# Eight value groups move from the delta levels into the last attention steps, and the modulation pieces are spread wider

### What is the reference?

```python
mod = silu(c) @ w_mod + b_mod                       # six rows of 1024: shift, scale and gate, twice
proj = modulate(x, sh1, sc1) @ w_in                 # one projection, split between two head groups
# forget attention ("fox"), 8 heads x 64
s = einsum('bqhd,bkhd->bhqk', q, k) * 64 ** -0.5 + Fq - Fk   # F: running sum of log forget gates
o_fox = softmax(masked s) @ v                       # prompt: over its 512 tokens
#   running sequences: k, v = 16 cached pages of 128 rows, found by the page table, and the new row
# gated delta rule, 8 heads x 64
o_gdn, S = gated_delta(q, k, v, g, beta, s0)        # a triangular solve for each chunk
x = x + g1 * (concat(o_gdn, o_fox) @ w_out)
# PEER: for each token and head the 16 best of 16384 experts, by two sets of 128 sub-keys
act = gelu(einsum('thkd,td->thk', peer_u[eidx], h2)) * gate
x = x + g2 * einsum('thk,thkd->td', act, peer_v[eidx])
y = rms(x) * final_norm_w
```

### Which lines change?

`value_turn` gives the step in which a value group is read. Before, groups 0 to 15 were read in steps 10 to 25, and groups 16 to 31 in the levels (four in the first, then two in each). After, groups 0 to 23 are read in steps 10 to 33, one in each, and groups 24 to 31 in the levels (two in the first, then one in each). Buffer 1 now serves until group 23, and buffer 3, which lies over the prompt's keys, takes its place from group 24 on (`buffer_of` counts the 32 key groups first). VectorE's wait before it writes the delta batch moves with it. The modulation pieces run in steps 1, 4, 8, ... 28 in place of 1, 4, 7, ... 22, and the loads and stores that SyncE ties to them move too. Work and bytes are the same.

```diff
-            return (0, 1 if m < 48 else 3, 2)[m % 3]
+            return (0, 1 if m < 56 else 3, 2)[m % 3]
...
-        MOD_AT = (1, 4, 7, 10, 13, 16, 19, 22)
+        MOD_AT = (1, 4, 8, 12, 16, 20, 24, 28)
...
         def value_turn(n):
 
-            return 10 + n if n < 16 else FOX_STEPS + (max(0, (n - 16) // 2 - 1) if LATE == 1 else (n - 16) * 7 * LATE // 16)
+            return 10 + n if n < 24 else FOX_STEPS + max(0, n - 25)
...
             dve.wait_ge(S("decays"), 3)
-            values_read(dve, 15)
+            values_read(dve, 23)
...
                 for n in range(32):
-                    if max(0, value_turn(n) - (3 if n < 16 else 2)) == z:
+                    if max(0, value_turn(n) - (3 if n < 24 else 2)) == z:
                         value_pages(n)
```

### Where does the old version spend its time?

How to read it: one execution, slowest core, us unless ns; L and a number is a source line. 1 busy time by engine, 2 the same in 40 slices (tenths; PEclk the granted TensorE clock), 3 DMA queues, 4 the chain that set the end, 5 groups by cost and what they waited for, 6 DMA issues and landing times. The chain is left out here.

```text
span 1994.1 us, 30897 instructions
## 1 busy us (share of the span) xinstructions
PE 1460.6 (73%) x10644; PEld 814.0 (41%) x10644; DVE 1331.6 (67%) x3076; ACT 661.5 (33%) x1990; POOL 796.6 (40%) x581
## 2 busy tenths in 40 slices
PE   6999988888967885666698576659866775665444
PEld 4445446665654551443365144335533441111001
DVE  4347666645488875766987576688767668776754
ACT  2211123122134442324354233345433343332322
POOL 0177651203024552344445234444424444444432
PEclk9998998989987997787699778879977885556555
DMA  7387758967869999999999999999999999999996
GB/s 313 121 299 251 240 181 269 334 214 223 313 243 411 421 422 422 419 421 421 401 420 421 422 416 422 421 393 419 414 417 415 421 401 409 409 414 421 421 422 286
DMA packets 130487, 723.79 MB, mean 363 GB/s; under 512 B 17072, under 2 KB 18993, under 8 KB 58389
## 3 DMA queue, kind: packets, MB, share of 16 engines
q0 software_dynamic: 75024, 545.82, 66.4%
q1 hardware_dynamic: 55309, 176.00, 24.5%
HBM read 712.77 MB, written 9.09 MB: 362 GB/s over the span
## 5 line engine op out<-in xcount | busy, mean ns | idle before, releaser
L2664 POOL DMA_INDIRECT RING<-in_peer_uv,R x446 | 517.9, 1161 | 774.7 <-PE bank L510 628.2
L2399 DVE SCALAR_TENSOR_TENSOR RING<-RING,MV 128x1024 f32<-128x1024 f32 x439 | 536.9, 1224 | 313.1 <-DMA RING<-in_peer_uv,R 302.0
L510 PE MATMUL bank<-RING,R 128*32 128x512 f32 (+1 forms) x1784 | 387.9, 805 | 371.8 <-ACT R L1466 368.1
L510 PE MATMUL bank<-R 128*128 128x128 f32 (+7 forms) x1960 | 351.4, 378 | 55.0 <-ACT R L1466 48.3
L1476 ACT ACTIVATE R<-R 128x2 f32<-128x2 f32 x256 | 52.0, 203 | 777.2 <-DVE RING L2399 627.0
L510 PEld LDWEIGHTS bank<-R 128*128 128x128 f32 (+4 forms) x1960 | 231.2, 191 | 168.8 <-issue 155.4
L510 PEld LDWEIGHTS bank<-RING,R 128*32 128x32 f32 (+1 forms) x1784 | 53.5, 122 | 504.1 <-issue 495.7
L510 PE MATMUL bank<-R,ident 128*32 128x4 f32 (+5 forms) x2500 | 200.5, 275 | 12.1 <-DVE R L2422 4.9
L510 PEld LDWEIGHTS bank<-HT,R 128*128 128x128 f32 x1024 | 138.5, 216 | 54.2 <-issue 54.2
L510 PE MATMUL bank<-HT,R 128*128 128x128 f32 (+1 forms) x1024 | 150.9, 308 | 0.2
L510 PE MATMUL bank<-HT,RING 128*128 128x512 f32 x320 | 140.6, 596 | 1.0 <-DVEq L1810 1.0
(11 more groups left out here) (334 smaller groups left out, 1738.1 us busy)
## 6 DMA issues: line engine op xcount, KB each, us to landing
R<-in_peer_wq SPq DMA_DIRECT2D x12, 2048.0 KB, 12.2
RING<-in_w_mod SPq DMA_DIRECT2D x11, 2048.0 KB, 9.1
R<-in_cache_v SPq DMA_DIRECT2D x84, 256.0 KB, 3.7
MV<-in_cache_k SPq DMA_DIRECT2D x64, 256.0 KB, 3.9
R<-in_cache_k SPq DMA_DIRECT2D x64, 256.0 KB, 3.6
R<-in_w_out SPq DMA_DIRECT2D x6, 2048.0 KB, 15.6
MV<-in_cache_v SPq DMA_DIRECT2D x44, 256.0 KB, 4.0
RING<-in_peer_uv,R POOLq DMA_INDIRECT x446, 11.2
```

What stands on the lines that cost most here:

```text
L510: i = nc.tensor.matmul(out, lhsT, rhs, start=start, stop=stop, **k)
L2399: V.scalar_tensor_tensor(u, u, 1.0, QUARTER[s_ % 4], ALU.mult, ALU.mult, accum_out=DOT[:, n % 4, s_:s_ + 1]).then_inc(S("dots"), 1)
L2664: nc.gpsimd.indirect_dma_start(UV[g % UN], None, a["peer_uv"][0], bass.IndirectOffsetOnAxis(ap=idx, axis=0)).then_inc(S(f"uv_in{g % UN}"), 16)
```

### What were the times without the change?

| | |
|---|---|
| time, median of 3 runs | 1997.2 us (1996.22 to 1999.59) |
| profiled execution, its own time | 1995.9 us |
| its span | 1994.1 us |
| busy: PE, DVE, ACT, POOL | 1460.6, 1331.6, 661.5, 796.6 us |
| mean granted TensorE clock | 0.809 |
| DMA | 723.79 MB, mean 363 GB/s |
| bytes moved in most slices from 600 us on | about 420 GB/s |
| first gather of expert rows starts | 558.29 us |
| attention steps, levels of the delta rule | about 300 to 440 us, 450 to 517 us |
| chain that ended last | gathers into RING 21% and into R 4% of the span, PE 10%, DVE 6% |

### What happened to the run time?

New time over old: 1.0052, so slower.

| | before | after |
|---|---|---|
| time, median (lowest to highest), 6 runs each | 1997.51 us (1996.22 to 1999.59) | 2007.86 us (2004.70 to 2012.46) |
| ratio, after to before | | 1.0052, 95% interval 1.0035 to 1.0068 |
| span of the profiled execution | 1994.1 us | 2006.4 us |
| first gather of expert rows | 558.29 us | 570.99 us |

The kernel became slower by half a per cent, where a gain of 6 us was forecast; 2007.86 us also lies above the range. The page after gives the same work and bytes in a longer span, and the gathers behind the changed part run at the same rate.

A forecast was written before the change was run, and what follows sets the result against it. Gathers from about 558 us keep DMA queues full; before them TensorE carries the order of work, with waits for value pages. Terms: -15 - 3 + 9 + 3 = -6 us, likeliest 1991.0 us, range 1984 to 1999.

The forecast's parts named there:

- eight groups fewer take 15 us out of the delta levels: Delta levels: 6.4 us of TensorE waits for values go and 8.8 us of matmuls move out, about 15 us less.
- the gathers only shift: From about 558 us on: the gathers, with DMA queues full at 420 GB/s, simply begin earlier by the 6 us gained.
- spreading the modulation pieces gives 3 us in steps 10 to 25: Steps around 340 to 410 us, DMA share 0.96: less load shrinks the 4.90 us wait and slow matmuls, some 3 us.
- the added steps cost 9 us of matmuls and 3 us of waits: Last attention steps: they take back 8.8 us of matmuls, have room for the bytes, and get 3 us of new waits.
- the stand of 9.3 us for the store: Last steps: the DMA-issuing engine stands 9.3 us for the sample state's store; a group for step 29 can't be issued meanwhile.
- The strongest other side: Last steps: blocked store and fuller queue starve each, 12 us of new waits, lower TensorE clock, near 2001 us; slower 0.12.

### Why was the prediction wrong?

**The main cause.** The kernel went from 1997.5 to 2007.9 us because SyncE could not hand out value groups (1 MB of cached values, four pages) as fast as the added steps would read them; these are the eight last attention steps, which now read one group each. A group costs SyncE 4.28 us, 1.88 to issue four transfers and 2.4 to look up four page numbers, and in the steps with a group each it worked with one pause only: from 405 to 470 us it waited 7.0 us in all, 6.8 of them for one store. It took 45.2 us to hand out the eight groups, and the steps that read them took 47.6 us. Two things made it dearer: 2 MB weight chunks that stood in the queue ahead of value groups and of that store, and the lower clock after the waits. With page numbers fixed in the program (other pages, the same number and size of transfers), the changed kernel took 1988.7 us, 0.9953 of the kernel before, and the kernel before with the same edit 0.9962: without the lookups the change costs nothing, though the chunks and the store are still there. With the lookups kept, taking the two chunks of output weights out of those steps gave 1.0018 (1.0005 to 1.0031), and not standing for the store 1.0012 (0.9999 to 1.0024), in place of 1.0052. So the greater part of the loss needed both: an issuing engine without slack, and the chunks and the store that delayed it or its loads. These effects meet in the same steps and may not be added up.

**That eight groups fewer take 15 us out of the delta levels: right.** It was 14.4 us to the first gather. The waits of 0.88, 2.13 and 3.36 us for values are gone, and the waits for VectorE's results grew by 1.7 us only.

**That the gathers only shift: right.** The first gather came 12.7 us later, the span grew by 12.3 us, and the rate behind stayed at about 420 GB/s.

**That spreading the modulation pieces gives 3 us in steps 10 to 25: wrong.** From the first value group to the sixteenth it was 79.5 us before and 80.2 after, with four pieces in between both times and one chunk load fewer ahead of the last group. SyncE had set their length before the change as well: it waited 0.3 us from 340 to 413 us, and with the lookups gone the steps fell to 73.5 us. So a lighter queue bought nothing there. On the whole kernel the sign was wrong too: with the spreading alone it took 2004.0 us, ratio 1.0039 (1.0017 to 1.0061). In the trace of that kernel a chunk goes out together with the 1 MB store of the sample state, the sixteenth group is read 12.9 us after its issue, and SyncE stands 10.8 us for the modulation row of step 28 before the next loads. That these two make up the loss is read from that trace; neither was undone by itself.

**That the added steps cost 9 us of matmuls and 3 us of waits: this is the step that failed.** They went from 23.5 to 47.6 us, 24.1 more, where 12 had been put. TensorE was busy for 15.5 us more. In that are 8.8 us of value matmuls (8 x 1.1), which had been counted, and what had not: one more turn of finished values (eight small matmuls) at 1.05, one modulation piece at 1.94, and 3.7 us that the same and the other matmuls of these steps took longer, which fits the granted clock of 0.50 behind the waits, with eight value matmuls at 1.94 us in place of 1.10. The waits for values were 12.4 us, 4.39 and 8.00, where 3 had been put. Against that, 3.8 us of idle time on TensorE that the steps had before were filled. The prediction called the steps roomy because the DMA share was 0.31 between 420 and 430 us. That row told of the engines that move bytes. The engine that issues them had to hand out eight more groups there, and the cost of one group on it (4.3 us, readable from two neighbouring issues in the kernel before) against a step of some 3 us was never set against the plan. It saw the stand of 9.3 us for the store and priced it too low for the same reason: SyncE had no slack to catch up with. Without the lookups these steps still took 14.0 us more and the levels 13.1 us less, so the 6 us of gain would not have come then either.

**The strongest other side was the case that came.** It spoke of 12 us of new waits, the lower clock and a time near 2001 us, with a chance of 0.12 for slower. The waits were of that size, 12.4 us; the time was still 7 us higher. Missing in it were the moved piece, the turn, most of the price of the lower clock, and the loss of the 3 us that the spreading was to give.

The Trainium skill, in "DMA: Bandwidth & Descriptors", section "Issuing engines are not separate DMA queues", says that starting transfers from several engines saves only the time on the sequencer, "which is usually small relative to the DMA itself". Here the traces disagree for transfers whose address is looked up: 4.28 us of SyncE for 1 MB, which at the 420 GB/s of the gathers moves in 2.5 us. Whether a second issuing engine would win the time back was not tried.

The same page's section "Anatomy of one DMA — SWDGE (gpsimd) path" says that the DMA engines do not wait on semaphores, and that a wait is served on the issuing sequencer before dispatch. The trace agrees: while SyncE stood for its store, from 426.7 to 433.5 us, the DMA engines worked off what it had issued before (share 0.86 from 428 to 433 us), and then had nearly nothing (0.12 from 433 to 438 us) until it issued the next group at 436.9 us.

**What stays open.** How the loss divides between SyncE's pace and the chunks ahead, since each run that relieved one also relieved the other or brought it out: SyncE's stand for the store fell from 6.8 to 2.4 us when the chunks went, and with the stand gone the next group waited behind a chunk. With the values moved alone the kernel took 1999.9 us, ratio 1.0021 (1.0007 to 1.0036), and with the pieces spread alone 1.0039, so each of the change's two parts carries a share, with wide intervals. Two kernels ran on another chip than the rest: the changed one without the two chunks in those steps, and the kernel before without the lookups. Their ratios are to the kernel before as measured on that chip.

### What carries over to other kernels?

Before work that needs loads is moved into a denser stretch, count the time of the issuing engine for one unit, lookups and waits included, against the time of one step; a low DMA share says nothing of it, and an engine whose list of waits is nearly empty while others wait for its loads is the one to suspect of setting the pace. An issuing engine that stands for one store or for one result holds every load behind it, so such waits belong where its queue has slack. When large and small transfers share a queue, look at what each small one is issued behind, above all when the rhythm of the large ones is changed.

### What did the runs show of the hardware?

- Looking up four page numbers into registers takes SyncE about 2.4 us: with lookups, groups are issued 4.28 us apart, at 1.88 us of issue; without them two groups went out in 3.65 us. Without them the kernel before fell by 0.38% and the changed one, against its own 1.0052, by 1.0%.
- A 1 MB group issued 3 us behind a 2 MB chunk was read 9.6 us after the start of its issue (456.19 to 465.81 us); the same group without the chunk after 5.8 us (450.26 to 456.08 us), and another one behind 2 MB and a store of 1 MB after 12.9 us (406.80 to 419.67 us).
- The waits of 4.39 and 8.00 us on TensorE were followed by a granted clock of 0.50, at which eight matmuls took 1.94 us in place of 1.10. In the run with the late output weights eight matmuls took 1.95 us behind a wait of only 0.23 us too, so the last wait alone does not tell the clock.
